# First expert's prompt rows gathered ahead of the samples' routes, and unread products put into two waits

**Profile.** The page is one execution under the profiler, slowest core; times in us unless marked ns, Lnnn a source line. Parts: engine busy times, 40 slices in busy tenths (PEclk is TensorE's granted clock), DMA queues, the critical chain, the costliest instruction groups (busy, mean ns, idle before and its releaser), DMA issues.

```text
span 1625.8 us, 21437 instructions
## 1 busy us (share of the span) xinstructions
PE 1552.3 (95%) x8440; PEld 1279.9 (79%) x8440; DVE 1005.0 (62%) x1282; ACT 787.0 (48%) x1143; POOL 362.8 (22%) x277
## 2 busy tenths in 40 slices
PE   8999999999988999999999988999999999999966
PEld 6877887677766888999777777888888888888842
DVE  5611111777644655222555458989889998999936
ACT  5411121555454013222422234887888887888834
POOL 0000000477862851000122111131111121111005
PEclk9999999999999999999999977999999999999987
DMA  9721111600333545000445536999999999999876
GB/s 356 260 76 39 43 56 59 174 23 19 118 104 132 184 170 193 27 21 1 156 156 175 175 130 251 385 368 396 387 382 399 398 389 393 385 392 398 342 283 282
DMA packets 86331, 352.69 MB, mean 217 GB/s; under 512 B 23512, under 2 KB 28248, under 8 KB 64474
## 3 DMA queue, kind: packets, MB, share of 16 engines
q1 hardware_dynamic: 76106, 331.41, 54.1%
q0 software_dynamic: 9216, 18.89, 3.0%
q10 hardware_dynamic: 912, 1.05, 0.2%
HBM read 321.93 MB, written 43.15 MB: 225 GB/s over the span
## 4 chain that ended last, share of the span: by engine, by line
PE 85%; DVE 5%; DMA 4%; ACT 3%; issue 1%; POOL 0%; SPq 0%; DVEq 0%; POOLq 0%; ACTq 0%
PE M L1348 23%; PE M L1067 12%; PE T L862 6%; PE M L835 6%; PE T L1348 5%; PE T L771 3%; DMA beside<-in_w_exp_up 3%; DVE rounded L1905 3%; PE M L771 3%; PE M L950 2%; PE T L1409 2%; PE T L1139 2%; PE T L1137 2%; PE T L1138 2%; PE M L1171 2%; PE M L1153 2%
## 5 line engine op out<-in xcount | busy, mean ns | idle before, releaser
L1905 DVE TENSOR_TENSOR rounded<-beside,rounded 128x1024 fp32r<-128x1024 f32 (+1 forms) x397 | 471.4, 1233 | 57.2 <-ACT rounded L1791 46.7
L1348 PE MATMUL M<-rounded 128*128 128x512 f32 x1908 | 461.3, 392 | 2.8 <-ACT rounded L1826 1.9
L1348 PEld LDWEIGHTS M<-rounded 128*128 128x128 f32 x1908 | 355.8, 188 | 77.7 <-ACT rounded L1826 2.1
L1791 ACT CAST rounded<-beside 128x1024 fp32r<-128x1024 f32 x256 | 258.9, 1050 | 80.9 <-DMA beside<-in_w_exp_up 75.4
L1067 PE MATMUL M<-rounded 128*128 128x512 f32 x816 | 196.7, 395 | 2.9 <-ACT rounded L1661 1.7
L1067 PEld LDWEIGHTS M<-rounded 128*128 128x128 f32 x816 | 150.1, 188 | 33.9 <-issue 2.0
L1801 ACT CAST rounded<-beside 128x1024 fp32r<-128x1024 f32 x128 | 125.2, 1049 | 24.2 <-DMA beside<-in_w_exp_down 22.3
L2573 POOL DMA_INDIRECT expert_rows<-beside,route_out x32 | 41.8, 1305 | 394.8 <-ACT beside L1832 389.5
L2506 POOL TENSOR_SCALAR arena<-arena,rinv 128x384 f32<-128x384 f32 (+7 forms) x64 | 110.2, 1726 | 48.9 <-DVE rinv L2033 48.7
L1348 PE MATMUL T<-rounded 128*128 128x512 f32 x384 | 108.7, 398 | 0.0
L1905 DVE TENSOR_TENSOR rounded<-T,rounded 128x512 fp32r<-128x512 f32 (+2 forms) x84 | 79.0, 944 | 20.7 <-ACT rounded L1674 17.7
(11 more groups left out here) (374 smaller groups left out, 2462.4 us busy)
## 6 DMA issues: line engine op xcount, KB each, us to landing
beside<-in_w_exp_gate SPq DMA_DIRECT2D x64, 1024.0 KB, 8.1
beside<-in_w_exp_up SPq DMA_DIRECT2D x64, 1024.0 KB, 10.9
beside<-in_w_exp_down SPq DMA_DIRECT2D x32, 2048.0 KB, 11.4
arena<-x_rows SPq DMA_DIRECT2D x27, 512.0 KB, 3.7
x_rows<-arena SPq DMA_DIRECT2D x18, 512.0 KB, 3.1
arena<-expert_rows SPq DMA_DIRECT2D x9, 1024.0 KB, 12.7
arena<-in_x_prompt SPq DMA_DIRECT2D x16, 512.0 KB, 3.9
arena<-in_cache_mem_k SPq DMA_DIRECT2D x8, 1024.0 KB, 5.7
```

The costliest lines, as they stand in the source:

```text
L1348: got = nc.tensor.matmul(out, x[xs], (high, low)[ws](w)[:, c:c + 512], start=(first and n == 0), stop=(last and n == 2))
L1791: nc.scalar.copy(as_both(high(c)), both_raw(c)).then_inc(gu_high, 1)
L1905: return nc.vector.tensor_tensor(out, x, highs.bitcast(f32), ALU.subtract)
```

**Starting point.**

| | before |
|---|---|
| median of three runs | 1626.03 us (1622.83 to 1627.28) |
| profiled execution | 1628.42 us, span 1625.8 us |
| mean granted TensorE clock | 0.978 |
| TensorE busy | 1552.3 us, 95% of the span |
| VectorE busy | 1005.0 us, 62% |
| ScalarE busy | 787.0 us, 48% |
| GpSimd busy | 362.8 us, 22% |
| granted clock, 941.5 to 965 us | 0.71 |
| granted clock, 965 to 990 us | 0.65 |
| granted clock, 1565 to 1590 us | 0.67 |

**Computes.**

```python
logits_g = xt @ w_router_group + b_router_group          # 4 groups
g = argmax(logits_g); pg = softmax(logits_g)[g]
le = (xt @ w_router_expert).reshape(T, 4, 8)[rows, g] + bias
top_v, top_i = top_k(le, 2)
gate = softmax(top_v) * pg
# rows sorted by expert (32 experts), then for each block of one expert e:
h = silu(xb @ w_g[e]) * (xb @ w_u[e])                    # 1024 -> 512
out[toks] += (h @ w_d[e]) * gate
x = layer_norm(ALPHA * x + out)
```

**Modification.** Expert 0's prompt rows are gathered from a map of the prompt tiles alone; the samples' rows are added in PSUM by a 0/1 matrix (`samples_at`). The samples' products are reordered, with those of the low parts last; these low parts move from GpSimd to VectorE. VectorE's splits of the first expert move, five of eight of them behind the routes. The ranks' two running counts over the tiles become one sum on VectorE (`picked`). Twenty unread products behind the routes go; 9 come ahead of the samples' turn, 4 behind the early map and 26 ahead of the last additions. Two steps of the deviation of tile 7 and its epsilon are shared otherwise between VectorE and GpSimd.

```diff
@@ SyncE
             store_x2(PT - 1)
+            sp.wait_ge(norm_out[0], 16 * 9)
             store_x2(PT)
@@ TensorE
             weigh_memory_rows(NB - 1)
+            turn_memory_rows(NB - 1)
+            hi, lo = chunks(rows_hi[0]), chunks(rows_lo[0])
+            def samples_high(c, ks):
+                for k in ks:
+                    for part in (high, low):
+                        nc.tensor.matmul(M[0][:, c:c + 512], hi[k], part(k)[:, c:c + 512], ...)
+            def samples_low(c, k):
+                return nc.tensor.matmul(M[0][:, c:c + 512], lo[k], high(k)[:, c:c + 512], ...)
+            pe.wait_ge(rows_high, 3 * NT)
+            pe.wait_ge(logits_done, 2 + PT - 1)
+            samples_high(0, range(4))
             turn_x2(PT - 1)
-            turn_memory_rows(NB - 1)
+            samples_high(0, range(4, KT))
             route_rows(PT - 1)
...
+            samples_high(512, range(KT))
             pe.wait_ge(o_low, NT)
...
+            for k in range(KT):
+                got = samples_low(0, k)
+            got.then_inc(product_ps, 1)
+            for k in range(KT):
+                samples_low(512, k).then_inc(w_used, 1)
             pe.wait_ge(softmax_in, 3)
...
-            for t in range(PT):
-                for counted in (ranks_last, totals):
-                    nc.tensor.matmul(counted, ones, picks[:, t * NE:(t + 1) * NE], start=(t == 0), stop=False)
+            for _ in range(9):
+                nc.tensor.matmul(M[1][:, 0:512], ident, tables[:, 0:512], start=True, stop=True)
             turn_x2(PT)
             route_rows(PT)
             pe.wait_ge(sel_ready, 1)
+            nc.tensor.matmul(ranks_last, ones, picked, start=True, stop=False)
...
+            got.then_inc(map_ps, 1)
+            for _ in range(4):
+                nc.tensor.matmul(M[0][:, 512:1024], sel_slot[:, 0, 0, :], sel_slot[:, 0, 0:4, :], start=True, stop=True)
             pe.wait_ge(softmax_in, 6)
...
+            nc.tensor.matmul(totals, ones, picked, start=True, stop=False)
             nc.tensor.matmul(totals, ones, picks[:, PT * NE:], start=False, stop=True).then_inc(rank_ps, 1)
-            for _ in range(20):
-                nc.tensor.matmul(M[0][:, 0:512], sel_slot[:, 0, 0, :], sel_slot[:, 0, 0:4, :], start=True, stop=True)
+            pe.wait_ge(sel_ready, 3)
+            for k in range(KT):
+                nc.tensor.matmul(T[0][:, k * P:(k + 1) * P], every(xr2[0], k), samples_at, start=(k % 4 == 0), stop=False)
...
-            turn_rows(0, 0, 0)
+            pe.wait_ge(xg_in[0], 16)
+            for k in range(KT):
+                got = nc.tensor.matmul(T[0][:, k * P:(k + 1) * P], every(xg[0], k), ident, start=False, stop=(k % 4 == 3))
+            got.then_inc(xgT_ps, 1)
...
+            for _ in range(26):
+                nc.tensor.matmul(T[0][:, 0:512], ident, tables[:, 0:512], start=True, stop=True)
             pe.wait_ge(wukT_ready, 2)
@@ ScalarE
             memory_rows(NB - 1)
-            turn_x2(PT - 1)
             memory_rows_turned(NB - 1)
             act.wait_ge(sxo_done, NB)
             out_high(PT)
+            turn_x2(PT - 1)
@@ VectorE
+            def early_map():
+                dve.wait_ge(map_ps, 1)
+                then(nc.vector.tensor_scalar(r_map[:, 0:1], M[1][:, 0:1], 0.0, 8192.0, ALU.is_equal, ALU.mult))
+                then(nc.vector.scalar_tensor_tensor(route_out[:, NE:], M[1][:, 0:1], -1.0, r_map[:, 0:1], ALU.add, ALU.add))
+                nc.vector.tensor_single_scalar(route_tok[:, NE:], route_out[:, NE:], 1, ALU.logical_shift_right).then_inc(routes_ready, 1)
+                nc.vector.tensor_copy(mapped, M[1][:, 0:NE])
...
+                if tiles.start == PT:
+                    early_map()
...
+                    dve.wait_ge(rows_high, 2 * NT + PT + 1)
+                    nc.vector.tensor_tensor(rows_lo[0], ..., ALU.subtract).then_inc(o_low, 1)
                     add_logits(PT - 1)
                     pick_experts(slice(0, PT), PT)
-                    split_gate_up(0, (0,))
...
-                    split_gate_up(0, (1, 2, 3))
...
+            nc.vector.tensor_reduce(picked, picks[:, 0:PT * NE].rearrange("p (t e) -> p e t", e=NE), AX.X, ALU.add)
             find_slots(slice(0, PT), PT, 0, sel_slot)
+            split_gate_up(0, (0,))
             add_logits(PT)
             pick_experts(slice(PT, NT), 1)
             find_slots(slice(PT, NT), 1, 1, sel_last)
...
+            then(nc.vector.tensor_scalar(samples_at, sel_last[:, 0, 0, :].bitcast(f32), r_hot[:, 0, PT, 0:1], None, ALU.mult))
+            nc.vector.scalar_tensor_tensor(samples_at, sel_last[:, 1, 0, :].bitcast(f32), r_hot[:, 1, PT, 0:1], samples_at,
+                                           ALU.mult, ALU.add).then_inc(sel_ready, 1)
+            dve.wait_ge(map_ps, 2)
+            then(nc.vector.tensor_tensor(mapped, M[1][:, 0:NE], mapped, ALU.add))
...
-            split_gate_up(0, range(4, KT))
+            split_gate_up(0, (1, 2))
+            gathered_low(0, 0)
+            split_gate_up(0, range(3, KT))
...
-            gathered_low(0, 0)
@@ GpSimd
-            out_low(PT)
...
-            gather(0, 0)
+            pool.wait_ge(norm_out[0], 16 * 9)
+            pool.wait_ge(norm_out[1], 16 * 8)
+            pool.wait_ge(routes_ready, 1)
+            gather(NE, 0)
+            pool.wait_ge(norm_out[0], 16 * 10)
+            pool.wait_ge(routes_ready, 2)
             gather(1, 1)
```

More of the change, by code:

```diff
@@ L314, in encoder_layer_kernel @@
         r_le, r_s8, r_pick1, r_pick2 = (route(NT, EG) for _ in range(4))
+        samples_at = conv_w[:, 2, 0:P]
         assert at[0] <= 39168
@@ L320, in encoder_layer_kernel @@
         r_count, r_over, r_end = (route(NE) for _ in range(3))
+        picked, mapped = r_end, r_over
         assert at[0] <= ARENA
@@ L1301, in _ @@
             weigh_memory_rows(NB - 1)
+            turn_memory_rows(NB - 1)
[3 more added lines that the diff above has]
+                    for part in (high, low):
+                        nc.tensor.matmul(M[0][:, c:c + 512], hi[k], part(k)[:, c:c + 512], start=(k == 0 and part is high), stop=False)
+            def samples_low(c, k):
+                return nc.tensor.matmul(M[0][:, c:c + 512], lo[k], high(k)[:, c:c + 512], start=False, stop=(k == KT - 1))
+            pe.wait_ge(rows_high, 3 * NT)
+            pe.wait_ge(logits_done, 2 + PT - 1)
+            samples_high(0, range(4))
             turn_x2(PT - 1)
-            turn_memory_rows(NB - 1)
+            samples_high(0, range(4, KT))
             route_rows(PT - 1)
-            pe.wait_ge(rows_high, 3 * NT)
+            samples_high(512, range(KT))
             pe.wait_ge(o_low, NT)
[L1307 to L1317, removed]
+            for k in range(KT):
[3 more added lines that the diff above has]
+                samples_low(512, k).then_inc(w_used, 1)
             pe.wait_ge(softmax_in, 3)
@@ L1330, in _ @@
             pe.wait_ge(sel_ready, 1)
+            nc.tensor.matmul(ranks_last, ones, picked, start=True, stop=False)
             for k in (0, 1):
                 for t in range(PT):
-                    nc.tensor.matmul(M[1][:, 0:NE], sel_slot[:, k, t, :], sel_blk[:, k, t, :], start=(k == 0 and t == 0), stop=False)
+                    got = nc.tensor.matmul(M[1][:, 0:NE], sel_slot[:, k, t, :], sel_blk[:, k, t, :], start=(k == 0 and t == 0), stop=(k == 1 and t == PT - 1))
+            got.then_inc(map_ps, 1)
+            for _ in range(4):
+                nc.tensor.matmul(M[0][:, 512:1024], sel_slot[:, 0, 0, :], sel_slot[:, 0, 0:4, :], start=True, stop=True)
             pe.wait_ge(softmax_in, 6)
@@ L1337, in _, with every @@
             for k in (0, 1):
-                got = nc.tensor.matmul(M[1][:, 0:NE], sel_last[:, k, 0, :], sel_blk[:, k, PT, :], start=False, stop=(k == 1))
+                got = nc.tensor.matmul(M[1][:, 0:NE], sel_last[:, k, 0, :], sel_blk[:, k, PT, :], start=(k == 0), stop=(k == 1))
             got.then_inc(map_ps, 1)
+            nc.tensor.matmul(totals, ones, picked, start=True, stop=False)
             nc.tensor.matmul(totals, ones, picks[:, PT * NE:], start=False, stop=True).then_inc(rank_ps, 1)
-            for _ in range(20):
-                nc.tensor.matmul(M[0][:, 0:512], sel_slot[:, 0, 0, :], sel_slot[:, 0, 0:4, :], start=True, stop=True)
+            def every(rows, k):
+                return rows.rearrange("p (c k) -> p k c", k=KT)[:, k, :]
+            pe.wait_ge(sel_ready, 3)
+            for k in range(KT):
+                nc.tensor.matmul(T[0][:, k * P:(k + 1) * P], every(xr2[0], k), samples_at, start=(k % 4 == 0), stop=False)
             def split_product(out, x, w, c, first, last):
@@ L1446, in _ @@
                     b = i + NE
-                    pe.wait_ge(sel_ready, i + 3)
+                    pe.wait_ge(sel_ready, i + 4)
                     for n in range(MORE):
@@ L1832, in results @@
                 nc.scalar.copy(yo[u], M[1][:, :]).then_inc(ye_rows, 1)
+            act.wait_ge(norm_out[0], 16 * 10)
```

(32 more changed lines are left out.)

**Forecast.** VectorE and the loads released by its splits were taken to set how early the loop can run. An end 5.8 us later, with the loop's 1 us gain, made about 5 us slower: 1631 us, range 1622 to 1638.

**After the run.** Run time went up by 0.76%.

The changed kernel takes 1637.96 us (median of eight, 1633.89 to 1642.82) beside 1626.62 us of the kernel before in the same rounds: ratio 1.0076, 95% interval 1.0065 to 1.0087, or 12 us slower (11 to 14). The profiled execution after took 1638.33 us, with a span of 1636.5 us and a mean granted clock of 0.985, against a span of 1625.8 us and 0.978 before. TensorE is busy for 1572.6 us, 20.3 us more; VectorE for 1013.5 us, 8.5 us more.

What follows compares the result with a forecast made beforehand.

Steps and rivals of the forecast that it cites:

- 5.8 us lost at the end: Before the last additions: 26 unread products outlast the wait for rows, so the additions end near 1617.5 instead of 1611.7.
- 1 us gained in the loop over the experts: Loop over the experts: despite TensorE's earlier start, it gains 1 us, perhaps nothing, as most of this is off the path.
- the 3 us between the routes and the first expert's products: Ahead of the first expert: VectorE reaches the routes near 985, and TensorE's first expert products start at about 988.
- The sum: VectorE's summed work: routes near 985, the first expert's last split near 996, the second expert's splits near 1002.
- The 6.4 us of gates and plan: VectorE, between the first expert's last split near 996 and the second expert's splits near 1002: 6.4 us of work.

**Why the forecast of 5 us slower fell short of 12 us.**

**The main cause is two waits, each worth about half.** The forecast was 1631 us, about 5 us slower: 5.8 us lost at the end, 1 us gained in the loop over the experts. The changed kernel took 1637.96 us, a ratio of 1.0076 to before, 12 us slower. Moving one VectorE operation, the low part of the first expert's gathered rows, behind the first expert's splits gave 1.0037; taking out the 26 unread products ahead of the last additions gave 1.0036; moving that operation and cutting the 26 to 15 gave 0.9995. So the order cost 6.3 us and the 26 products 6.5 us by the ratios, each give or take some 3.5 us.

**The end was foreseen.** The prediction priced a 512-column fp32 product at 0.87 us, let 26 of them run 22.7 us, past the arrival of the first rows, and made the end 5.8 us later. The trace has 52 records in 22.48 us, 0.865 us a product, and 5.10 us from the experts' last product to the last addition beyond before; the 26 put alone into the kernel before cost 6.8 us (4.1 to 9.4) and gave the same 46.35 us from the experts' last product to the last addition. Against the changed kernel without the 26, where that stretch took 39.74 us, the trace has 6.6 us; the profiled execution of before paid more for half clock there and took 41.25. The Trainium skill, FP8 and Floating Point Precision, section TensorE Precision Notes, says that true fp32 takes four passes through the array; four passes of 512 columns at 2.4 GHz are an estimate of 0.853 us, and the trace agrees with 0.865.

**The step that failed is the 3 us between the routes and the first expert's products, and with it "the loop thus gains 1 us, perhaps nothing".** The sum had VectorE at the routes near 985 and the first expert's products at about 988. The routes came at 985.16, the products at 994.16: 9.0 us, because the sixteen products that turn the samples' and the prompt rows took 4.15 and 3.92 us, where the turn of eight alone took 1.16 us before. As fp32 products instead of turns they are two records each. The granted clock does not explain it: it was 0.50 over the first eight and 0.90 over the second, which took about as long; a weight load took 0.336 us in either, against 0.194 us in the turn before.

**VectorE's order turned this lateness into lost time.** The low part of the gathered rows stands behind the third of eight splits, so VectorE idled 6.54 us for rows that TensorE was still turning, with five ready splits behind it. The sum put the last split near 996, 11 us behind the routes; it ended at 1001.04, 15.9 us behind them, of which 9.3 us were work. (Seven of the eight splits stand behind the routes, not five as the prediction counted; five stand behind the gathered rows.) The last split releases the load of the second expert's second half, which was to leave one or two us later and left 6.7 us later, at 1001.44 instead of 994.73. The 6.4 us of gates and plan came as forecast, so that the second expert's splits began at 1007.42 instead of near 1002. Its gathered low part stands behind a split of that second half and was ready 4.7 us later than before. TensorE, through with the first expert 4.5 us sooner, idled 8.56 us for it. The experts' last product came 5.65 us later in the trace, although the first expert started 4.53 us sooner. With the low part moved behind the splits the same sixteen products stood in the way, but VectorE's idling fell to 0.87 us, TensorE's to 0.85 and 1.21 us, and the time by 6.3 us.

**A stop is paid twice.** Behind the 8.56 us, TensorE's granted clock was 0.50 until 1020.4, and twelve products took 5.75 us instead of 2.73. The Trainium skill, TensorE: Matmul & The Clock Gate, Part 1, calls the throttled clock the default state that activity releases; the trace agrees, with half clock behind the stop and full clock (1.00) from 1020.4 on.

**An earlier TensorE was worth little, as forecast, but not for the reason given.** With the 26 products at the end of both, the change with VectorE's order repaired took 1630.48 us and the kernel before 1631.47: ratios 1.0037 and 1.0042, so that all the rest of the change gains 0.8 us, not clear of nothing. The prediction argued that VectorE and the loads released by its splits set how early the loop can run. The traces show them holding TensorE only at the second expert. From the first expert's first product to the second expert's second group, TensorE took 17.4 us in both kernels with the repaired order against 14.27 before: 1.9 us more of work, as the first products ran at a granted clock of 0.51 to 0.58 instead of 1.00, and 1.3 us more of waits. From there to the experts' last 24 products it took 551.4 us in both and 551.7 before. So about half of a start 6.2 to 6.5 us sooner is spent by the second expert; the traces keep some 3 us of it, more than the times show, and that difference stays open.

**What to carry to other kernels.**

When work is moved ahead, check in which place of each in-order engine's list its wait lands: an operation that waits for late rows belongs behind everything that is ready and that releases a load. A wait of 6.54 us on VectorE, an engine busy 62% of the span, delayed one buffer's load and with it TensorE, which stood for 8.56 us and then ran at half clock. Unread products that bridge a wait have to end before it does: count the time of one at its own dtype (0.865 us here) and divide the wait by it, since 15 (13.04 us) ended with the wait of 14 us and 26 cost 6.5 us. A chain of waits that runs through loads does not yet say that they hold the busiest engine: here TensorE was busy for 84.83 of the 85.71 us of such a chain.

**What was not expected of the hardware.**

The spread within one kernel goes largely with the granted clock. The ten runs with the low part behind the splits go from 1626.24 us at a mean clock of 0.991 to 1634.46 us at 0.986, and the eight of the changed kernel from 1633.89 us at 0.988 to 1642.82 us at 0.982. So half per cent differences need several runs, and one profiled execution may lie 4 us from its kernel's median.

The 26 unread products keep TensorE's clock up: the granted clock was 1.00 over all of them, and the additions behind them ran at full clock from the first. Without them, in the kernel before, the clock was 0.50 from 1584.4 to 1590.3. Keeping the clock up was worth less than the time that they stood in the way: without them the kernel was 6.5 us faster by the ratios.
